# Router logits from the residual rows, and a top four by striking out, ahead of a mixture of experts

## What was changed

The router logits are now made from x1 itself. The router weights are multiplied once by the norm's gain, row by row; the logits of the shift are made once, for all rows, and added to the router's bias; each row's logits are multiplied by the reciprocal of its root mean square when they are summed. ScalarE squares each half by itself into a PSUM bank. The first multiplication of h2 (by the gain) comes with each half of the residual, the second (by the row's factor, with the shift added) later, for the last tile behind the selection. The top four are marked by `match_replace`, which strikes out the values that `max` found; what differs from the logits is selected. TensorE has eight more transposes and eight more products in the first tile, and the order of the work on each engine is another.

```diff
--- before.py
+++ after.py
@@ -621,25 +625,35 @@
             for f in range(4, KD):
                 mix_copy(f)
             act.wait_ge(mt_done, KD)
-            for i in range(NT + 1):
+            def rows_out(i):
+                act.wait_ge(h2_ready, 2 * i + 2)
+                act.dma_start(h2_dram[i * P:(i + 1) * P, :], h2[:, i, :]).then_inc(h2_out, 16)
+                act.dma_start(acc_rows[i * P:(i + 1) * P, :], x1[:, i, :]).then_inc(acc_set, 16)
+
+            for i in range(NT):
+                act.wait_ge(x1_ready, 2 * i + 1)
+                act.activation(ps[3][:, :], x1[:, i, 0:512], ACT.Square, accum_out=ss2[:, 2 * i:2 * i + 1]
+                               ).then_inc(sq_done, 1)
+                act.wait_ge(sq_done, NT + 1 + 3 * i)
+                act.activation(half2[:, i:i + 1], ss2[:, 2 * i:2 * i + 1], ACT.Identity, scale=1.0 / D, bias=epscol
+                               ).then_inc(sq_done, 1)
                 if i >= 1:
-                    act.wait_ge(h2_ready, 2 * i)
-                    act.dma_start(h2_dram[(i - 1) * P:i * P, :], h2[:, i - 1, :]).then_inc(h2_out, 16)
-                    act.dma_start(acc_rows[(i - 1) * P:i * P, :], x1[:, i - 1, :]).then_inc(acc_set, 16)
-                    act.wait_ge(h2t_done, 2 * i - 1)
-                    if i >= 3:
-                        act.wait_ge(lg_done, i - 2)
-                    act.copy(h2T[:, (i - 1) % 2, 0:4, :], ps[0][:, :])
-                    act.wait_ge(h2t_done, 2 * i)
-                    act.copy(h2T[:, (i - 1) % 2, 4:8, :], ps[1][:, :]).then_inc(h2t_copied, 1)
-                if i < NT:
-                    act.wait_ge(x1_ready, 2 * i + 2)
-                    act.activation(h2[:, i, :], x1[:, i, :], ACT.Square, accum_out=ss2[:, i:i + 1]).then_inc(sq_done, 1)
-                    act.wait_ge(sq_done, NT + 1 + i)
-                    act.activation(rs2[:, i:i + 1], ss2[:, i:i + 1], ACT.Sqrt, scale=1.0 / D, bias=epscol
-                                   ).then_inc(std_ready, 1)
+                    rows_out(i - 1)
+                act.wait_ge(x1_ready, 2 * i + 2)
+                act.activation(ps[3][:, :], x1[:, i, 512:1024], ACT.Square, accum_out=ss2[:, 2 * i + 1:2 * i + 2]
+                               ).then_inc(sq_done, 1)
+                act.wait_ge(sq_done, NT + 3 + 3 * i)
+                act.activation(rs2[:, i:i + 1], ss2[:, 2 * i + 1:2 * i + 2], ACT.Sqrt, scale=1.0 / D,
+                               bias=half2[:, i:i + 1]).then_inc(std_ready, 1)
+                act.wait_ge(h2t_done, 2 * i + 1)
+                if i >= 2:
+                    act.wait_ge(lg_done, i - 1)
+                act.copy(h2T[:, i % 2, 0:4, :], ps[0][:, :])
+                act.wait_ge(h2t_done, 2 * i + 2)
+                act.copy(h2T[:, i % 2, 4:8, :], ps[1][:, :]).then_inc(h2t_copied, 1)
             act.wait_ge(top_diff, 1)
             act.activation(wts, wts, ACT.Exp).then_inc(top_exp, 1)
+            rows_out(NT - 1)
 
             def sigmoid(r, n):
                 act.wait_ge(glu_ready[r], n)
@@ -894,22 +908,41 @@
 
             dve.wait_ge(mods_spread, 6)
             dve.wait_ge(xr_in, 16)
-            def norm2(i):
+            def router_weights():
+                dve.wait_ge(cols_done, 3)
+                turned = [ps[6 + y][:, :].rearrange("p (cc j r) -> p j cc r", cc=4, j=4)[:, :, :, 0] for y in range(2)]
+                as2_ = lambda v: v.rearrange("p (j cc) -> p j cc", j=2)
+                dve.tensor_copy(as2_(a2col), turned[0][:, 0:2, :])
+                dve.tensor_copy(as2_(sh2col), turned[1][:, 2:4, :]).then_inc(mod_half, 1)
+                dve.memset(scored4[:, :, NE:36], MARK)
+                dve.wait_ge(late_in, 64)
+                dve.wait_ge(cols_done, 4)
+                then(dve.tensor_tensor(rbias, ps[2][:, 0:NE], rbias, ALU.add))
+                dve.tensor_tensor(wr, wr, a2col.unsqueeze(2).broadcast_to([P, KD, NE]), ALU.mult).then_inc(mod_half, 1)
+
+            def scale_rows(i, half):
+                cols = slice(512 * half, 512 * half + 512)
+                dve.wait_ge(x1_ready, 2 * i + half + 1)
+                then(dve.tensor_tensor(h2[:, i, cols], x1[:, i, cols], a2b[:, cols], ALU.mult))
+
+            def root(i):
                 dve.wait_ge(std_ready, NT + 1 + i)
                 then(dve.reciprocal(rs2[:, i:i + 1], rs2[:, i:i + 1]))
+
+            def norm2(i):
                 for c_ in (slice(0, 512), slice(512, 1024)):
-                    then(dve.scalar_tensor_tensor(h2[:, i, c_], x1[:, i, c_], rs2[:, i:i + 1], a2b[:, c_],
-                                                  ALU.mult, ALU.mult))
-                    dve.tensor_tensor(h2[:, i, c_], h2[:, i, c_], shift2b[:, c_], ALU.add).then_inc(h2_ready, 1)
+                    dve.scalar_tensor_tensor(h2[:, i, c_], h2[:, i, c_], rs2[:, i:i + 1], shift2b[:, c_],
+                                             ALU.mult, ALU.add).then_inc(h2_ready, 1)
 
             def logits_turned(i):
                 dve.wait_ge(lg_turned, i + 1)
                 then(dve.tensor_reduce(logits[:, i, :], ps[7][:, 0:P].rearrange("p (g e) -> p e g", g=4), AX.X, ALU.add))
-                if i == 0:
-                    dve.wait_ge(late_in, 64)
-                dve.tensor_tensor(logits[:, i, :], logits[:, i, :], rbias, ALU.add).then_inc(lg_ready, 1)
+                dve.scalar_tensor_tensor(logits[:, i, :], logits[:, i, :], rs2[:, i:i + 1], rbias, ALU.mult, ALU.add
+                                         ).then_inc(lg_ready, 1)
                 dve.wait_ge(lg_ready, i + 1)
                 then(dve.max(top8[:, i, :], logits[:, i, :]))
+                then(dve.memset(top8[:, i, TOPK:8], MARK))
+                then(dve.match_replace(struck[:, i, :], top8[:, i, :], scored4[:, i, :], STRUCK))
 
             def logits_copy(i):
                 dve.wait_ge(lg_done, i + 1)
@@ -924,35 +957,30 @@
                 dve.wait_ge(op_read, t + 1)
                 dve.tensor_tensor(x1[:, i, cols], x1[:, i, cols], tmp, ALU.add).then_inc(x1_ready, 1)
 
-            for i in range(NT + 2):
+            for i in range(NT + 1):
                 if i < NT:
                     residual(i, 0)
+                    scale_rows(i, 0)
+                if i == 0:
+                    router_weights()
+                if 1 <= i < NT:
+                    logits_copy(i - 1)
                 if i >= 2:
                     logits_turned(i - 2)
                 if i < NT:
                     residual(i, 1)
-                    norm2(i)
-                if 1 <= i < NT + 1:
-                    logits_copy(i - 1)
-
-            dve.wait_ge(lg_ready, NT)
-            fourth = top8[:, :, 3:4].broadcast_to([P, NT, NE])
-            dve.tensor_tensor(above, logits, fourth, ALU.is_gt)
-            dve.tensor_tensor(equal, logits, fourth, ALU.is_equal)
+                    scale_rows(i, 1)
+                    if i < NT - 1:
+                        root(i)
+                        norm2(i)
+
+            logits_copy(NT - 1)
+            root(NT - 1)
+            logits_turned(NT - 1)
             dve.tensor_tensor(wts, logits, top8[:, :, 0:1].broadcast_to([P, NT, NE]), ALU.subtract).then_inc(top_diff, 1)
-            dve.wait_ge(top_diff, 1)
-            then(dve.tensor_reduce(room, above, AX.X, ALU.add))
-            then(dve.tensor_scalar(room, room, -1.0, float(TOPK), ALU.mult, ALU.add))
-            src = equal
-            for y, d in enumerate((1, 2, 4, 8, 16)):
-                dst = count[y % 2]
-                dve.tensor_copy(dst[:, :, 0:d], src[:, :, 0:d])
-                then(dve.tensor_tensor(dst[:, :, d:NE], src[:, :, d:NE], src[:, :, 0:NE - d], ALU.add))
-                src = dst
-            then(dve.tensor_tensor(src, src, room.unsqueeze(2).broadcast_to([P, NT, NE]), ALU.is_le))
-            then(dve.tensor_tensor(src, src, equal, ALU.mult))
-            then(dve.tensor_tensor(above, above, src, ALU.add))
+            then(dve.tensor_tensor(above, struck[:, :, 0:NE], logits, ALU.not_equal))
             dve.tensor_copy(sel_bf, above).then_inc(sel_ready, 1)
+            norm2(NT - 1)
             dve.wait_ge(top_exp, 1)
             then(dve.tensor_tensor(wts, wts, above, ALU.mult))
             then(dve.tensor_reduce(wsum, wts, AX.X, ALU.add))
@@ -1337,20 +1365,37 @@
                              wout[:, k, 512 * half:512 * half + 512], k == 0, k == KD - 1)
                 ins.then_inc(op_done, 1)
 
-            def turn_h2(i):
+            def turn_mods():
+                pe.wait_ge(mod_ready, 4)
+                pe.wait_ge(pt_ready, NU)
+                pe.wait_ge(o_ready, NU)
+                for y, r in enumerate((2, 1)):
+                    for cc in range(4):
+                        ins = pe.transpose(ps[6 + y][:, P * cc:P * cc + P], modv[:, r, P * cc:P * cc + P], ident[:, :])
+                ins.then_inc(cols_done, 1)
+
+            def shift_logits():
+                pe.wait_ge(mod_half, 5)
+                pe.wait_ge(late_in, 64)
```

(44 more changed lines are left out.)

## What the kernel has to compute

```python
x = x + gate1 * (mix @ w_out[l])
h = rms_norm(x, g_ffn[l]) * (1 + scale2) + shift2
x = x + gate2 * moe_ffn(h, ...)

def moe_ffn(h, w_router, b_router, w_gu, b_gu, w_dn, b_dn):
    logits = tokens @ w_router + b_router          # 512 x 32
    top_logits, top_idx = lax.top_k(logits, TOP_K)
    top_w = jax.nn.softmax(top_logits, axis=-1)
    # each token goes to its four experts: gate/up, clamped SwiGLU, down, weighted sum
```

## Where the time went without the edit

| | |
|---|---|
| runs | 1547.73, 1536.28, 1542.97 us; median 1542.97 |
| profiled execution | 1540.41 us, its span 1538.7 us |
| busy share | PE 84%, DVE 29%, ACT 12%, POOL 14% |
| chain that ended last | PE 77%, issue 12%, DVE 7%, DMA 3% |
| 281 to 312 us (projections) | PE busy 30.04 of 31 us, DMA share 0.19 |
| 312 to 340 us (router, lists) | PE busy 7.31 of 28 us, PE clock 0.57, DMA share 0.50 |
| 400 to 1400 us (experts) | PE clock 0.88 to 0.95, DMA share 0.89 to 1.00 |
| eight transposes of a row tile | 1.04 us |
| route matmuls of a tile | 0.64 us |
| GpSimd idle before its IOTA at 262.37 us | 7.08 us, put down to issue |

### Its profile

The page is one execution under the profiler, slowest core; times in us unless marked ns, Lnnn a source line. Parts: engine busy times, 40 slices in busy tenths (PEclk is TensorE's granted clock), DMA queues, the critical chain, the costliest instruction groups (busy, mean ns, idle before and its releaser), DMA issues.

```text
span 1538.7 us, 33324 instructions
## 1 busy us (share of the span) xinstructions
PE 1292.7 (84%) x12680; PEld 591.0 (38%) x12681; DVE 445.4 (29%) x1426; ACT 178.7 (12%) x465; POOL 211.1 (14%) x179
## 2 busy tenths in 40 slices
PE   5999988949987997697879987888799889869984
PEld 2356454423433443333333333343344334323432
DVE  3279865451221222022112221211122212211222
ACT  3033233110000000000000000000000000000002
POOL 0000712021111111111111111111011111101111
PEclk9999999969999999799889999999899989979997
DMA  9845127248999799979998999999999999998984
GB/s 329 325 148 181 42 77 313 82 167 311 393 375 363 256 359 383 372 282 389 368 340 322 384 368 348 346 383 395 338 366 374 353 341 392 346 386 334 373 327 134
DMA packets 106844, 479.56 MB, mean 312 GB/s; under 512 B 12768, under 2 KB 25456, under 8 KB 71696
## 3 DMA queue, kind: packets, MB, share of 16 engines
q1 hardware_dynamic: 87104, 449.35, 75.7%
q0 software_dynamic: 15072, 18.75, 6.2%
q10 hardware_dynamic: 4432, 8.09, 1.5%
HBM read 463.70 MB, written 17.04 MB: 312 GB/s over the span
## 4 chain that ended last, share of the span: by engine, by line
PE 77%; issue 12%; DVE 7%; DMA 3%; ACT 1%; SPq 1%; POOL 0%; DVEq 0%; POOLq 0%; ACTq 0%
PE ps L1127 73%; PE ps L1408 2%; DMA reg_h<-h_rows,small 2%; DVE reg_x L850 1%; PE ps L1452 1%; DMA ring<-in_w_ada 1%; PE ps L1249 1%; DVE small L816 1%; DVE ring L818 0%; SPq L300 0%; DVE ring L795 0%; DMA ring<-moe_rows 0%; DVE ring L1120 0%; DVE reg_x L1004 0%; DVE reg_x L1006 0%
## 5 line engine op out<-in xcount | busy, mean ns | idle before, releaser
L1127 PE MATMUL ps<-ring,reg_h 128*32 128x512 f32 (+2 forms) x5312 | 676.5, 603 | 0.0
L1127 PEld LDWEIGHTS ps<-ring,reg_h 128*32 128x32 f32 (+1 forms) x5312 | 208.1, 116 | 377.4 <-issue 369.7
L1127 PE MATMUL ps<-ring,reg_x 128*32 128x256 f32 x5056 | 309.4, 405 | 0.0
L448 POOL DMA_INDIRECT moe_rows<-reg_h,small x79 | 122.5, 1550 | 842.0 <-DVE reg_h L1016 823.6
L1127 PEld LDWEIGHTS ps<-ring,reg_x 128*32 128x32 f32 x5056 | 180.3, 118 | 115.7 <-issue 26.7
L646 ACT ACTIVATE reg_x<-reg_x 128x256 f32<-128x256 f32 x79 | 32.9, 416 | 1000.0 <-DVE reg_x L1003 1000.0
L1127 PE MATMUL ps<-reg_s,reg_q 128*32 128x256 bf16 (+1 forms) x632 | 52.4, 381 | 96.4 <-issue 83.2
L1016 DVE SCALAR_TENSOR_TENSOR reg_h<-ps,small,mod 128x256 f32<-128x256 f32 x79 | 36.7, 484 | 313.1 <-PE ps L1127 313.1
L1127 PE MATMUL ps<-reg_h,ring 128*128 128x512 f32 (+1 forms) x272 | 98.1, 612 | 3.9 <-DVE mod L869 2.8
L1408 PE MATMUL ps<-ident,reg_h 96*128 96x96 f32 x264 | 36.3, 294 | 69.1 <-issue 65.4
L1003 DVE TENSOR_SCALAR reg_x<-ps 128x256 f32<-128x256 f32 x79 | 33.3, 422 | 201.6 <-PE ps L1127 201.6
(11 more groups left out here) (223 smaller groups left out, 780.5 us busy)
## 6 DMA issues: line engine op xcount, KB each, us to landing
ring<-in_w_gu SPq DMA_DIRECT2D x256, 1024.0 KB, 7.8
ring<-in_w_dn SPq DMA_DIRECT2D x128, 1024.0 KB, 9.3
ring<-in_w_ada SPq DMA_DIRECT2D x16, 1024.0 KB, 4.9
ring<-in_w_ada SPq DMA_DIRECT2D x14, 512.0 KB, 12.4
ring<-in_w_in SPq DMA_DIRECT2D x16, 448.0 KB, 10.0
ring<-in_w_out SPq DMA_DIRECT2D x8, 512.0 KB, 7.2
reg_x<-in_x SPq DMA_DIRECT2D x4, 512.0 KB, 8.1
reg_q<-in_x ACTq DMA_DIRECT2D x1, 2048.0 KB, 16.4
```

The source lines that it names most:

```text
L448: pool.indirect_dma_start(acc_dram, bass.IndirectOffsetOnAxis(ap=ids, axis=0), ysb[r], None, bounds_check=(T + NPAD) * 4 - 1, compute_op=A ...
L1127: return pe.matmul(o, l, r, start=start, stop=stop, **kw)
```

## A guess before measuring

GpSimd's chain to expert 0's one-hot was taken as the bound: 2.2 + 2.1 = 4.3 us later, moving all expert loads, 1543 + 4 = 1547, about 1 us faster if its stand shortens. Forecast 1546 us, range 1538 to 1553.

## Measured

The edit cost 2.0% of the run time.

The kernel after takes 1569.4 us, median of four runs (1569.01 to 1570.48), beside 1539.62 us (1530.85 to 1547.73) for the kernel before with its new run. The ratio is 1.0196, 95% interval 1.0135 to 1.0256: the kernel after is slower, by 1.4 to 2.6%. The profiled execution took 1569.60 us, its span is 1567.9 us.

What follows compares the result with a forecast made beforehand.

Steps and rivals of the forecast that it cites:

- all loads move with expert 0, and nothing else changes behind it: Expert loads: released by expert 0's first matmuls, all move with the one-hot's 4.3 us delay; 1543 + 4 = 1547.
- rival in the prediction: GpSimd's stand shortens towards 7.08 us, about 1 us faster; or it shrinks and TensorE keeps its clock, giving 1538.
- GpSimd's chain decides the one-hot, VectorE's saving buys nothing: Expert 0's one-hot: VectorE's and GpSimd's chains meet within 0.1 us, so shortening only VectorE's, by 5 us, buys nothing.
- the one-hot comes 4.3 us later: Handover to experts: 2.2 us from the later residual half plus 2.1 from TensorE, if GpSimd's stand is fixed.
- the 2.2 us that were forecast for the new order: Last residual half: ends 3.7 us behind the projection instead of 1.5, as VectorE handles logits of tiles 2 and 1 first.
- The additions to TensorE: Ahead of the last residual half's end: eight more transposes (1.04 us) and eight small products (about 1 us).
- 4.3 us of handover appear in the time: Total time: the one-hot's 4.3 us delay carries to all expert loads, 1543 + 4 = 1547.
- GpSimd's stand is a fixed cost or shrinks with the loads: Before GpSimd's IOTA: 12.16 us stays, or shortens towards 7.08 as down-projection loads start later, about 1 us faster.

## Review

### Why the prediction was wrong

The forecast was 1546 us, with 1538 to 1553 as its range and 0.92 for a time within 1% of before. The change makes the kernel 2% slower: 1569.4 us instead of 1539.62.

**What made the kernel slower.** The main cause is not in the router. The change puts 24 more matmuls and 24 more weight loads on TensorE's queue ahead of the loop over the experts, and the loop's code then lies so that TensorE stands still in it at more places. With 24 idle products (48 instructions) alone put into the kernel before, it took 1566.47 us instead of 1540.52, ratio 1.0173 (1.0103 to 1.0244), where the whole change has 1.0196 (1.0135 to 1.0256). With 104 idle products (208 instructions) put into the kernel after, which makes 256 matmuls and weight loads more than before in all, it took 1541.15 us, ratio 0.9997 (0.9965 to 1.0029). The expert stage, from the first weight load of expert 1 to that of expert 31, took 1113.3 us before, 1133.8 after, 1132.8 with the loop moved alone, and 1110.9 with the change and the loop moved on by 256. A later start of the experts is not the cause: in this last run they start 4.9 us later than before, and their stage is not longer.

**How it acts.** The new stands follow places in the code: 2.4 to 3.8 us before the second expert's row transposes in every round of the loop, right behind a jump, and 1.2 to 1.8 us inside the third expert's down projection in seven of eight. In the page of the kernel before, 2.87 MB of instructions come in 175 packets, 16.4 KB each, and moving the loop by 256 instructions brings the old stands back. So a wait for the program itself is the reading that fits. The Trainium skill ("Runtime: NRT & Kernel Launch", section "Instruction fetch mechanics") says that instructions are fetched in blocks of 16 KiB, 256 instructions, one after another, and that a taken branch to a block outside the window held must wait for a fetch. These runs agree on the 256 and on the place behind the jump.

The traces also show packets of instructions beside the stands. In the kernel after, one starts at 402.69 us and takes 1.19; the second expert's transposes, idle since 402.91, start at 405.61, 1.73 us behind its end. This is its line in the DMA queues between 402.6 and 402.8 us (packets, MB, share of 16 engines):

```profile
q8 instruction: 1, 0.02, 37.2%
```

In all eight rounds this stand ends 1.62 to 1.77 us behind the end of such a packet, and in all eight with the loop moved alone 1.62 to 1.76 us. Over the five traces it is so for each of the 112 stands of more than 1.5 us before row transposes in the loop (1.60 to 1.84 us), where fewer than one in twenty moments taken at random lie so. The seven stands in the down projection end 1.2 to 1.5 us behind a packet. That the time depends on the code's place is shown by the two runs that move it; that a fetch ends the stands is read from this agreement in time, as the packets do not say for which engine they came. Which offsets are good was not worked out.

**Step: all loads move with expert 0, and nothing else changes behind it.** This is the step that failed. The prediction's sum, 1543 us and 4 us of later start, took the expert stage for a block of fixed length that is shifted, and put what instructions ahead of the loop do to it at nothing, without a reason. The stage shifted by 5.6 us and grew by 20.5, and the loop moved alone gives 19.5 of these. No rival in the prediction had a price for it, and the range was therefore too narrow above.

**Step: GpSimd's chain decides the one-hot, VectorE's saving buys nothing.** Right. VectorE had the selection cast at 325.78 us instead of 327.14, 9.9 us behind the last projection by its end where about 10 were forecast, although the projections ended 5.7 us later, and then waited 6.02 us for GpSimd's slot constants.

**Step: the one-hot comes 4.3 us later.** It came 5.5 us later. The last residual half took the 2.2 us that were forecast for the new order: its first operation starts 2.17 us behind the end of the last projection (309.13 + 7.03 to 318.33) where it had started 0.10 us behind it (303.44 + 7.03 to 310.57). The additions to TensorE took 1.04 and 1.87 us, 0.8 more than the 2.1 reckoned. Another 1.2 us were there before the projections began, and their first half ran from 252.03 for 9.02 us (16 matmuls; later halves 7.03), at a granted clock of 0.77 between 251 and 262 us, a mix of 2.4 and 1.2 GHz, against 0.99 before. That need not be the change: with the loop moved alone, the last residual half also came 3.4 us late in its execution. Against this, GpSimd's stand and copies were 2.1 us shorter together (11.73 for 12.16, 1.75 for 2.81, 0.76 for 1.39).

**Step: 4.3 us of handover appear in the time.** Open. With the change and 208 idle instructions more, where TensorE's stands are as before, the later start is still there (4.9 us at expert 1's first load) and the ratio to the kernel before is 0.9997, whose interval reaches to 4.5 us above. A cost of four us is just inside, none at all is likelier.

**Step: GpSimd's stand is a fixed cost or shrinks with the loads.** The first is what the change itself showed: 11.73 us where it had been 12.16, although the down-projection loads that were to shorten it started at 320.02 instead of 310.73. It was 11.6 to 12.2 us in four executions, but 7.40 us in the kernel before with six memsets (5.97 us) put in ahead of it. So it is not a fixed cost; what sets its length stays open.

### What to carry to other kernels

A kernel with a long loop of jumps has a component in its time that depends on where the loop's code lies: before a change ahead of such a loop is judged, look whether the loop itself got slower, and if so move its code by idle instructions and time it again; here 48 idle instructions in the kernel before cost 1.7%, and 208 in the kernel after gave the 2% back. Where an engine stands on "issue" at the same place of every round, look whether an instruction packet lands just before it goes on. Compare stage by stage, from one fixed event to another, as a total hides that untouched code changed. And where two chains meet within 0.1 us, price both before the saving on one is counted.

### What the runs showed of the hardware

- TensorE's time in an unchanged loop moved by 20 us of 1113 with 48 instructions ahead of it, and came back at 256.
- Stands on "issue" of more than 1.5 us before the row transposes of the loop ended 1.60 to 1.84 us behind the end of a 16 KB instruction packet, 112 of 112 in five traces.
- At the slow place the times lay closer together: 1569.01 to 1570.48 us in four runs, and 1562.44 to 1567.20 in four with the loop moved alone, beside 1528.9 to 1545.34 in eighteen runs of the kernel before. Four runs are few to claim it.
- GpSimd's stand between the copies of gate2 and its IOTA, 12.16 us, was 7.40 us with memsets between them, and from the end of the copies to the IOTA it grew only from 12.2 to 13.5 us.
- With VectorE idle, GpSimd's three copies of 96x128 took 0.76 us; beside a busy VectorE 1.39 us.
